# Moving one head's softmax behind the merge in VectorE's order, and placing the SBUF tensors in another sequence

### What is the reference?

```python
def neighbourhood_attention(zq, zk, zv, rpb, w_o):
    ...
    s = jnp.einsum('brqhd,brkwhd->bhrqkw', q, k).astype(jnp.float32) + bias.astype(jnp.float32)
    s = jnp.where(col_mask[:, None, :], s, MASK_NEG)
    p = jax.nn.softmax(s.reshape(b, NA_HEADS, rows, GRID_W, kh * GRID_W), axis=-1)
    ...
def memory_cross_attention(zq, mem_n, w_kv, w_o):
    ...
    s = jnp.einsum('bthd,bmhd->bhtm', q, kv[:, :, 0]).astype(jnp.float32)
    p = jax.nn.softmax(s, axis=-1).astype(zq.dtype)
    o = jnp.einsum('bhtm,bmhd->bthd', p, kv[:, :, 1]).reshape(b, t, CA_WIDTH)
    return o @ w_o
...
merged = jax.nn.sigmoid(g_hg) * y_hg + jax.nn.sigmoid(g_na) * y_na + jax.nn.sigmoid(g_ca) * y_ca
x = x + merged @ w_out[l]
```

### What was edited?

VectorE's order in the merge loop is turned round. The logits of head i+1 no longer stand at the top of iteration i: they come after the merge of fill i, directly before the normalisation and the output remainder. The order on TensorE, ScalarE and GpSimd stays. Besides, the arena of reused buffers is put behind all other tensors in SBUF, `raw` is placed first and `h` after `sq`, and the bound on the arena's size goes.

```diff
-        h = place("h", [2, KT, S], R32)
-        arena = (top[0] + 127) // 128 * 128
-        top[0] = arena + 1024 * ARENA_KIB
-        raw = place("raw", [RAW, 16, P])
+        raw = place("raw", [RAW, 16, P])      # now ahead of w_hi
...
+        h = place("h", [2, KT, S], R32)       # now behind sq
...
+        arena = (top[0] + 127) // 128 * 128   # now behind soft, the last one
...
-            att_logits(0)
-            att_norm(0)
+            def att_slot(i):
+                if i < NHEADS:
+                    att_logits(i)
+                    att_norm(i)
+                if 2 <= i < NHEADS + 2:
+                    att_lo(i - 2)
+
+            att_slot(0)
...
             for i, (name, j) in enumerate(MERGE_FILLS):
                 gates[0] += 1
-                if i + 1 < NHEADS:
-                    att_logits(i + 1)
                 feed_behind(name, j)
                 wait_gate(gates[0])
...
-                if i + 1 < NHEADS:
-                    att_norm(i + 1)
-                if 2 <= i + 1 < NHEADS + 2:
-                    att_lo(i - 1)
                 if i >= 17:
                     merge_lo(i - 17)
+                att_slot(i + 1)
             merge_lo(7)
```

More of the change, by code:

```diff
@@ L43 @@
 SBUF_WORDS = 52912
-ARENA_KIB = 84
 PJ = 3
@@ L213, in program @@
         soft = place("soft", [2, 3, 2])
+        arena = (top[0] + 127) // 128 * 128
         def at(kib, name, *shape, dt=F32):
-            assert 1024 * kib + 4 * np.prod(shape) <= 1024 * ARENA_KIB, name
             return place(name, list(shape), dt, offset=arena + int(1024 * kib))
```

### Where does the old version spend its time?

How to read it: one execution, slowest core, us unless ns; L and a number is a source line. 1 busy time by engine, 2 the same in 40 slices (tenths; PEclk the granted TensorE clock), 3 DMA queues, 4 the chain that set the end, 5 groups by cost and what they waited for, 6 DMA issues and landing times.

```text
span 974.4 us, 16396 instructions
## 1 busy us (share of the span) xinstructions
PE 942.9 (97%) x6822; PEld 887.8 (91%) x6822; DVE 627.5 (64%) x842; ACT 514.7 (53%) x790; POOL 326.4 (33%) x136
## 2 busy tenths in 40 slices
PE   7999999999999999999999999999999999999997
PEld 7998986999998878899999999899899799999885
DVE  5998576566664257657688987867555555666523
ACT  6843465544444356655535346555544556665632
POOL 0000000343444410001645533655685224443441
PEclk9999999999999999999999999999999999999999
DMA  9652343555555645445533325344355455555551
GB/s 358 222 192 87 141 150 136 213 175 183 193 185 176 212 158 184 149 166 183 187 102 130 130 87 152 131 165 137 131 173 200 168 162 198 182 174 179 185 198 43
DMA packets 30441, 162.65 MB, mean 167 GB/s; under 512 B 9089, under 2 KB 9489, under 8 KB 11936
## 3 DMA queue, kind: packets, MB, share of 16 engines
q1 hardware_dynamic: 30304, 161.53, 48.3%
q0 software_dynamic: 64, 0.08, 0.0%
HBM read 160.48 MB, written 1.12 MB: 166 GB/s over the span
## 4 chain that ended last, share of the span: by engine, by line
PE 88%; DVE 7%; ACT 3%; issue 1%; DMA 0%; DVEq 0%; ACTq 0%
PE pj L1526 55%; PE acc L1591 18%; PE pj L1544 5%; PE acc L1763 3%; PE acc L1626 1%; DVE w_lo L978 1%; ACT w_hi L585 1%; PE acc L1608 1%; DVE y L1030 1%; PE st L1626 1%; ACT sq L591 1%; DVE ret_inv L1141 1%; DVE h L1036 1%; PE acc L1840 1%; PE acc L1819 0%
## 5 line engine op out<-in xcount | busy, mean ns | idle before, releaser
L548 POOL TENSOR_TENSOR w_lo<-raw,w_hi 128x1024 fp32r<-128x1024 f32 x124 | 312.9, 2528 | 627.4 <-ACT w_hi L585 627.3
L1526 PE MATMUL pj<-h,w_hi 128*128 128x256 f32 x2816 | 511.0, 284 | 6.6 <-DVE h L1036 3.9
L585 ACT CAST w_hi<-raw 128x1024 fp32r<-128x1024 f32 x284 | 296.6, 1049 | 348.7 <-PE pj L1526 247.4
L1526 PEld LDWEIGHTS pj<-h,w_hi 128*128 128x128 f32 x2816 | 439.3, 192 | 9.6 <-issue 4.6
L1526 PE MATMUL pj<-h,w_lo 128*128 128x256 f32 x1408 | 398.4, 283 | 0.0
L978 DVE TENSOR_TENSOR w_lo<-raw,w_hi 128x1024 fp32r<-128x1024 f32 x160 | 198.1, 1247 | 120.1 <-ACT w_hi L585 107.3
L1526 PEld LDWEIGHTS pj<-h,w_lo 128*128 128x128 f32 x1408 | 270.1, 192 | 0.0
L1591 PE MATMUL acc<-w_hi,ff 128*128 128x512 f32 x352 | 94.2, 389 | 0.0
L1591 PEld LDWEIGHTS acc<-w_hi,ff 128*128 128x128 f32 x352 | 65.9, 188 | 13.5
L1197 DVE TENSOR_TENSOR ff<-prod_tmp,ff 128x256 fp32r<-128x256 f32 x44 | 53.9, 1227 | 0.9 <-ACT ff L941 0.9
L1591 PE MATMUL acc<-w_lo,ff 128*128 128x512 f32 x176 | 54.2, 389 | 0.0
(11 more groups left out here) (241 smaller groups left out, 1169.5 us busy)
## 6 DMA issues: line engine op xcount, KB each, us to landing
raw<-wstream SPq DMA_DIRECT2D x142, 1024.0 KB, 4.9
toep_t<-toep SPq DMA_DIRECT2D x16, 96.0 KB, 3.2
x<-x_tok SPq DMA_DIRECT2D x2, 512.0 KB, 5.4
mem<-mem_tok SPq DMA_DIRECT2D x1, 1024.0 KB, 12.0
w_ple<-wproj SPq DMA_DIRECT2D x1, 1024.0 KB, 7.5
out_t<-y SPq DMA_DIRECT2D x4, 256.0 KB, 2.3
decay<-decay_tab SPq DMA_DIRECT2D x1, 768.0 KB, 7.2
gain_mix_pre<-gains SPq DMA_DIRECT2D x1, 512.0 KB, 6.6
```

What stands on the lines that cost most here:

```text
L548: nc.gpsimd.tensor_tensor(w_lo[:, u % UNITS], unit_of_raw(u), as_f32(w_hi[:, u % UNITS]), ALU.subtract).then_inc(lo_ready["pool"], 1)
L585: nc.scalar.copy(w_hi[:, u % UNITS], unit_of_raw(u)).then_inc(hi_ready, 1)
L1526: last = mm(dst, w[a], src[:, b, kt], start=n == 0 and i == 0, stop=n == kts - 1 and i == 2)
```

### What were the times without the change?

| what | value |
|---|---|
| time, median of 3 runs | 976.27 us |
| profiled execution, its own time | 976.27 us |
| its span | 974.4 us |
| TensorE (PE) busy | 942.9 us, 97% |
| VectorE (DVE) busy | 627.5 us, 64% |
| ScalarE (ACT) busy | 514.7 us, 53% |
| GpSimd (POOL) busy | 326.4 us, 33% |
| chain that ended last, by engine | PE 88%, DVE 7%, ACT 3%, issue 1% |

### What happened to the run time?

The changed kernel takes 986.17 us, the median of 4 runs (983.49 to 987.03); the kernel before took 976.06 us beside it (4 runs, 974.8 to 977.78). The medians stand 10.1 us apart. The time lies above the range that was forecast.

What follows compares the result with a forecast made beforehand. TensorE was taken to bound the kernel where the change acts. Three or four short slots losing 0.4 to 0.7 us each, about 2 us, less up to 1.1 us regained, gave about +1 us: 977.3 us, range 975.4 to 980.6.

Steps and rivals of the forecast that it cites:

- no change that matters: Whole kernel: predicted 977.3 us; a time within 0.2% had a chance of 0.57, slower by over 0.2% 0.35.
- The places: New addresses in SBUF: said to change no size and no count of instructions, and given no cost.
- The bound on the gain: TensorE between 600 and 770 us: the new order can win at most about 1.1 us.
- two waits of TensorE: Weight loads waiting for VectorE: 0.7 us for normalised probabilities, 0.4 us for a bank a merge had not yet read.
- The delay of head 8: Head 8's slot: logits start 0.74 us later; with 0.08 us of slack, transposes start some 0.7 us late.
- the lead: Odd neighbourhood heads: scores lie there early, logits wait for the next fill's gate; lead used up, not much more.
- the merge as 0.41 us: Head 8's slot on VectorE: length of the merge that goes ahead of the logits after the change.
- its 0.4 to 0.7 us: Three or four short slots: loss expected in each, about 2 us together.
- The strongest way to a slower kernel: All eight neighbourhood heads late by 0.7 us, none absorbing another's delay: TensorE loses 5.6 us, about 981.9 us.

### Why was the prediction wrong?

**The main causes.** The change made the kernel 0.9% slower (ratio 1.0091), by two costs of like size. The new places in SBUF alone cost 4.0 us (ratio 1.0041), and the new order on VectorE alone 5.9 us (1.006); together 1.0% against 0.9% measured. The forecast was 977.3 us, no change that matters.

**The places were given nothing; they cost 4.0 us.** The prediction said that new addresses change no size and no count of instructions, and gave them nothing. This is the step that failed first. The tensors that now stand ahead of the arena (the region of reused buffers) moved its start from a remainder of 128 bytes by 512, which `w_hi` has too, to one of 256. From then on the 512-column matmuls that load a tile of the arena and stream `w_hi` or `w_lo` were slower: in the down projections 232.4 ns from one to the next instead of 226.8, with a median duration of 393 ns instead of 389. At 5.6 ns for each of the 720, this comes to the 4.0 us. Matmuls of the same form that load `h`, whose remainder stayed at 128, remained at 389 ns. Moving the arena up by 384 bytes, with the other new places and the old order, brought the time back (977.36 us against 977.45), and moving the arena of the kernel before up by 128 bytes cost 3.9 us (981.72 us, ratio 1.004) with the order untouched.

**The bound on the gain held; nothing was regained.** The prediction took TensorE for the engine that bounds the stretch, and the order to win 1.1 us at most, and it took up to 1.1 us off the cost for two waits of TensorE. No run was measurably faster than the kernel before. But nothing of the deduction came about: the wait of 0.7 us was head 10's transposes waiting for normalised probabilities, which the new order makes later, and it grew to 2.8 us; the waits for a bank that a merge had not yet read came to 0.8 us instead of 0.4.

**The delay of head 8 was read in the right order, and too large.** The prediction shifted head 8's logits (scores with bias, maximum, negation) by the merge and had its transposes some 0.7 us late; they waited 0.25 us, as the negation took 0.67 us instead of 1.04. For head 9, whose scores lie there early, it expected the lead to be used up and not much more; its transposes waited 0.33 us. So far TensorE lost what was forecast or less. Two things were missing from the sum, and both act behind head 9.

**The merge is longer in the very slots that are short.** A fill is one bank of the merge stage. In the fills of the second and third branch a product and an addition make up the merge. The addition took 0.42 us when alone and 1.97 us beside a subtraction on GpSimd that ended 0.28 us ahead of it. The sum took the merge as 0.41 us, from a row of the first branch, which has no addition. The Trainium skill, page SBUF — State Buffer, section SBUF: two separate sides, says that a VectorE operation with two inputs in SBUF and a GpSimd operation that reads SBUF lock each other out of a shared pair of ports for a whole instruction. The trace agrees, with those 0.42 and 1.97 us. The old order was held up beside the same subtraction as well, in the tiny negation (1.63 us for 128x2 in the slot of fill 8), but there the logits had started ahead of the gate.

**The slots are not independent; the order closed a ring.** The prediction let each slot lose its 0.4 to 0.7 us and end there. In the new order the logits wait for the merge, the merge for the gate (the activation on ScalarE that a merge needs), and the next gate stands in ScalarE's order behind the exponential, which waits for the logits. One round took 8.1 us from gate 8 to gate 9 (before: 6.9), and 6.6 from gate 9 to gate 10 (before: 5.8). What each round was late went to the next head, and TensorE stood for 2.6 us before head 10's transposes (before: 0.5). Its granted clock then fell: the mean of the 10 us from 690 on was 0.83 (before: 1.00), so that part of them ran at 1.2 instead of 2.4 GHz, and four transposes took 1.11 us instead of 0.66; in the next 10 us it was 1.00 again. The Trainium skill, page TensorE: Matmul & The Clock Gate, section Part 1, says that the default state is throttled and that activity releases the throttle; the 0.83 directly after the wait agrees. In the changed kernel's trace the stretch with the attention grew by 3.6 us (from 236.03 to 239.60), of which 2.1 us are this wait (2.6 less 0.5); the rest is small waits and the lower clock. With the order changed alone the stretch grew by 3.9 us.

**The ring was shown by cutting it.** With the new order in the old places, but the logits of the last four heads back ahead of the gate, the kernel took 978.72 us against 978.56. With all logits behind the gate, but the addition moved behind them, it took 977.19 us against 978.56. In both TensorE waited 0.9 us in all for probabilities.

**The strongest way to a slower kernel named the wrong thing.** The prediction priced it at eight heads late by 0.7 us each, 5.6 us. That the order's 5.9 us came near is luck: the runs show one long wait at head 10 and a lower clock behind it, and the 4.0 us of the places had no part in that price.

**What stays open.** The order's cost is 4.2 to 7.6 us by its interval, and its trace shows 3.9 us in the attention stretch. The rest goes with a lower mean clock in its executions (0.989 to 0.993, against 0.991 to 0.998), part of it ahead of the reordered instructions, and no run shows that the order causes it. Nor was it tried whether the arena's remainder counts by itself or against that of `w_hi`, and whether it counts by 512 or by 256 bytes. A hint on the first: the 16 matmuls of 512 columns whose two operands both lie in the arena (`w_ple`, `p_in`) had a median of 592 ns with the arena at either remainder; but they run at another pace, so this does not decide it.

### What carries over to other kernels?

When a layout in SBUF is changed, compare the remainder of each matmul operand's start before and after, and look at the duration of one matmul form by form: an arena start that was only rounded to 128 bytes cost 2.5% of each 512-column matmul of the down projections here (232.4 against 226.8 ns), and 384 bytes of padding gave it back. Before an operation is put behind another on an in-order engine, follow the waits round through the other queues: if the path comes back to its start, compare one round with the slot it has to fit, with each operation at its longest duration in that stretch.

### What did the runs show of the hardware?

The duration of a matmul with a 512-column moving operand from `w_hi` or `w_lo` changed with the place of its stationary tile: 389 ns for all but a few at a remainder of 128 bytes by 512 (the same as the moving operand's), and mostly between 390 and 404 ns, with a median of 393, at 256. Matmuls with 256 columns did not show it: those that load `mem_n`, a tile of the same arena, took 285 ns on the mean before and 284 after. With the arena tile as the moving operand of 256 columns, the new remainder even helped a little: the last 396 matmuls of the merge stage, a third of which stream such a tile (`o_ca`, `o_na`), took 47.42 us in the three traces with the arena at 256 and 47.70 in the five with it at 128. What inside the chip makes the difference isn't shown.
